# LayerNorm's weights and biases folded into the next modulation's columns

## The edit

Two further parameter columns per feature, `lng` and `lnb`, hold the weights and biases of five LayerNorms. `dve_ln` now computes `FM`, the next modulation's columns with them folded in: scale' = g * scale, shift' = b * scale + shift. The rows are transposed once they are normalized, without weights and biases, into PSUM banks 4 to 7 instead of 0 to 3. The weights and biases are applied to the rows in the next stage, by VectorE alone (`dve_ln_gain`), behind the transposes; GpSimd's share in them is gone. The low part of each stage's first weights goes from GpSimd to VectorE, at the end of `dve_hT`. After the last LayerNorm, VectorE applies weights and biases block by block, and each block is stored by itself.

```diff
-    def dve_ln(i, y_of, order=TILES, gated=None):
+    def dve_ln(i, y_of, order=TILES, gated=None, mod=None):
...
+        if mod:
+            sc, sh = mod
+            dve.tensor_tensor(FM[:, 0:8], prm("lng")[:, 8 * i:8 * i + 8], sc, ALU.mult).then_inc(d.up(), 1)
+            dve.tensor_tensor(FM[:, 8:16], prm("lnb")[:, 8 * i:8 * i + 8], sc, ALU.mult).then_inc(d.up(), 1)
+            dve.wait_ge(*d.now())
+            dve.tensor_tensor(FM[:, 8:16], FM[:, 8:16], sh, ALU.add).then_inc(d.up(), 1)
+        if i:
+            dve.wait_ge(*moved.now())
...
-            if k == 2:
-                dve.wait_ge(*scale.at(2))
-                dve.wait_ge(ln.sem, 32 * (i + 1))
-                dve.tensor_tensor(xs[:, tb, :], xs[:, tb, :], lng, ALU.mult).then_inc(d.up(), 1)
...
-        dve.wait_ge(*gain.at(1))
-        dve.tensor_tensor(xs[:, 0, :], xs[:, 0, :], lnb, ALU.add).then_inc(moved.up(), 1)
-        dve.wait_ge(*d.now())
-        dve.tensor_tensor(xs[:, 1, :], xs[:, 1, :], lnb, ALU.add).then_inc(moved.up(), 1)
+
+    def dve_ln_gain(i, after):
+
+        ln, moved = sg.of("ln_loaded", "ln_done")
+        dve.wait_ge(ln.sem, 32 * (i + 1))
+        for tb in range(2):
+            dve.wait_ge(*after(tb))
+            dve.tensor_tensor(xs[:, tb, :], xs[:, tb, :], lng, ALU.mult).then_inc(d.up(), 1)
+            dve.wait_ge(*d.now())
+            dve.tensor_tensor(xs[:, tb, :], xs[:, tb, :], lnb, ALU.add).then_inc(moved.up(), 1)
...
-    def pool_ln_gain(i):
-        ln, scale, gain = sg.of("ln_loaded", "ln_scaled", "ln_gain")
-        pool.wait_ge(*scale.at(1))
-        pool.wait_ge(ln.sem, 32 * (i + 1))
-        pool.tensor_tensor(xs[:, 0, :], xs[:, 0, :], lng, ALU.mult).then_inc(gain.up(), 1)
...
     def pe_turn():
-        moved, turned = sg.of("ln_done", "x_turned")
+        scale, turned = sg.of("ln_scaled", "x_turned")
         for tb in range(2):
-            pe.wait_ge(*moved.at(tb + 1))
+            pe.wait_ge(*scale.at(tb + 1))
             for c in range(8):
                 at = c % 2 * 256 + tb * 128
-                t = pe.transpose(PS[:, c // 2, at:at + 128], xs[:, tb, c * 128:(c + 1) * 128], ident)
+                t = pe.transpose(PS[:, 4 + c // 2, at:at + 128], xs[:, tb, c * 128:(c + 1) * 128], ident)
             t.then_inc(turned.up(), 1)
...
         def dve_route():
-            dve_hT(2 * layer, sc, sh, HH, HL)
+            dve_hT(2 * layer, HH, HL)
+            dve_lo(sp_, wq, 0, 0)
             for h in range(HEADS):
                 if h == 0:
                     dve_lo(sp_, wq, 1, 1)
+                    dve_ln_gain(2 * layer, turned_of(2 * layer))
...
         def pool_route():
-            pool_lo(sp_, wq, 0, 0)
...
     def dve_pool():
-        dve_hT(1, mod1[:, 8:16], mod1[:, 0:8], HH, HL)
-        for n in range(1, 4):
+        dve_hT(1, HH, HL)
+        for n in range(2):
+            dve_lo(pl, "pin", n, n)
+        dve_ln_gain(1, turned_of(1))
+        for n in range(2, 4):
             dve_lo(pl, "pin", n, n)
...
     def dve_moba():
-        dve_hT(3, mod2[0][:, 8:16], mod2[0][:, 0:8], HH, HL)
+        dve_hT(3, HH, HL)
+        dve_lo(mo, "min", 0, 0)
         dve_lo(mo, "min", 1, 1)
         for n in range(16):
             if n + 2 < 16:
                 dve_lo(mo, "min", n + 2, n + 2)
+            if n == 0:
+                dve_ln_gain(3, turned_of(3))
...
-        dve_hT(4, mod2[1][:, 8:16], mod2[1][:, 0:8], HH, HL)
+        dve_hT(4, HH, HL)
+        dve_lo(gd, "gin", 0, 0)
...
         dve_lo(gd, "gin", 1, 1)
+        dve_ln_gain(4, turned_of(4))
         dve.wait_ge(*zeros)
...
         dve_ln(5, lambda k: y.at(k + 1))
+        dve_ln_gain(5, lambda tb: sg["ln_scaled"].at(tb + 1))
...
-    sp.wait_ge(*sg["ln_done"].at(2))
-    sp.dma_start(out_d.rearrange("(t p) d -> p t d", p=128), xs).then_inc(stored, 16)
-    sp.wait_ge(stored, 16)
+    for tb in range(2):
+        sp.wait_ge(*sg["ln_done"].at(tb + 1))
+        sp.dma_start(out_d[tb * 128:(tb + 1) * 128, :], xs[:, tb, :]).then_inc(stored, 16)
+    sp.wait_ge(stored, 32)
```

More of the change, by code:

```diff
@@ L79 @@
 PRM = [("ab0", 48), ("ab1", 48), ("a20", 24), ("a21", 24),
-       ("sgub", 4), ("psc", 8), ("conv", 96)]
+       ("sgub", 4), ("psc", 8), ("conv", 96), ("lng", 40), ("lnb", 40)]
 ROWS = [("lam", 256), ("dng", 128), ("alog", 8), ("dt", 8), ("nw", 128), ("kept_end", 0), ("sg", 512), ("sb", 512)]
@@ L196, in build @@
     CR = sb("CR", 1024)
+    FM = sb("FM", 16)
     PS = nc.alloc_psum_tensor("PS", [128, 8, 512], F)
@@ L365, in pool_ln @@
     def pool_ln(i):
-        ln, = sg.of("ln_loaded")
+        ln, moved = sg.of("ln_loaded", "ln_done")
+        if i:
+            pool.wait_ge(*moved.now())
         for j in range(2):
@@ L376, in ln_parts @@
         return SM[:, 0:24], SM[:, 24:28], SM[:, 28:30], SM[:, 30:32]
-    def dve_ln(i, y_of, order=TILES, gated=None):
+    def dve_ln(i, y_of, order=TILES, gated=None, mod=None):
         st, mv, rs, nm = ln_parts()
-        gate, ln, var, sd, nrm, scale, gain, moved = sg.of(
-            "gate", "ln_loaded", "ln_var", "ln_sd", "ln_shift", "ln_scaled", "ln_gain", "ln_done")
+        gate, var, sd, nrm, moved = sg.of("gate", "ln_var", "ln_sd", "ln_shift", "ln_done")
+        if mod:
[4 more added lines that the diff above has]
+            dve.tensor_tensor(FM[:, 8:16], FM[:, 8:16], sh, ALU.add).then_inc(d.up(), 1)
+        if i:
+            dve.wait_ge(*moved.now())
         dve.wait_ge(*(gated or gate.at(1)))
@@ L420, in dve_ln, with turned_of @@
         normalize(late, 2)
-        dve.wait_ge(*gain.at(1))
-        dve.tensor_tensor(xs[:, 0, :], xs[:, 0, :], lnb, ALU.add).then_inc(moved.up(), 1)
-        dve.wait_ge(*d.now())
-        dve.tensor_tensor(xs[:, 1, :], xs[:, 1, :], lnb, ALU.add).then_inc(moved.up(), 1)
+    def dve_ln_gain(i, after):
+        ln, moved = sg.of("ln_loaded", "ln_done")
+        dve.wait_ge(ln.sem, 32 * (i + 1))
[4 more added lines that the diff above has]
+            dve.tensor_tensor(xs[:, tb, :], xs[:, tb, :], lnb, ALU.add).then_inc(moved.up(), 1)
+    def turned_of(i):
+        return lambda tb: (sg["x_turned"].sem, 2 * i + tb + 1)
     def act_ln():
@@ L443, in act_ln, with act_hT @@
         scaled(1)
-    def pool_ln_gain(i):
-        ln, scale, gain = sg.of("ln_loaded", "ln_scaled", "ln_gain")
-        pool.wait_ge(*scale.at(1))
-        pool.wait_ge(ln.sem, 32 * (i + 1))
-        pool.tensor_tensor(xs[:, 0, :], xs[:, 0, :], lng, ALU.mult).then_inc(gain.up(), 1)
     def pe_turn():
-        moved, turned = sg.of("ln_done", "x_turned")
+        scale, turned = sg.of("ln_scaled", "x_turned")
         for tb in range(2):
-            pe.wait_ge(*moved.at(tb + 1))
+            pe.wait_ge(*scale.at(tb + 1))
             for c in range(8):
                 at = c % 2 * 256 + tb * 128
-                t = pe.transpose(PS[:, c // 2, at:at + 128], xs[:, tb, c * 128:(c + 1) * 128], ident)
+                t = pe.transpose(PS[:, 4 + c // 2, at:at + 128], xs[:, tb, c * 128:(c + 1) * 128], ident)
             t.then_inc(turned.up(), 1)
-    def act_hT(i, sc, sh, HH):
+    def act_hT(i, HH):
+        sc, sh = FM[:, 0:8], FM[:, 8:16]
         turned, h_dve, h_hi = sg.of("x_turned", "h_dve", "h_hi")
@@ L468, in act_hT @@
                 for c in (2 * q, 2 * q + 1):
-                    act.activation(hT[:, c, :], PS[:, q, c % 2 * 256:c % 2 * 256 + 256], ACT.Identity,
+                    act.activation(hT[:, c, :], PS[:, 4 + q, c % 2 * 256:c % 2 * 256 + 256], ACT.Identity,
                                    bias=sh[:, c:c + 1], scale=sc[:, c:c + 1]).then_inc(a.up(), 1)
@@ L474, in act_hT, with dve_hT @@
             act.copy(HH[:, 2 * q:2 * q + 2, :], hT[:, 2 * q:2 * q + 2, :]).then_inc(h_hi.up(), 1)
-    def dve_hT(i, sc, sh, HH, HL):
+    def dve_hT(i, HH, HL):
+        sc, sh = FM[:, 0:8], FM[:, 8:16]
         turned, h_dve, h_hi, h_lo = sg.of("x_turned", "h_dve", "h_hi", "h_lo")
@@ L481, in dve_hT @@
                 c = 2 * q
-                dve.tensor_scalar(hT[:, c, :], PS[:, q, 0:256], sc[:, c:c + 1], sh[:, c:c + 1], ALU.mult, ALU.add)
+                dve.tensor_scalar(hT[:, c, :], PS[:, 4 + q, 0:256], sc[:, c:c + 1], sh[:, c:c + 1], ALU.mult, ALU.add)
                 c = 2 * q + 1
-                dve.tensor_scalar(hT[:, c, :], PS[:, q, 256:512], sc[:, c:c + 1], sh[:, c:c + 1],
+                dve.tensor_scalar(hT[:, c, :], PS[:, 4 + q, 256:512], sc[:, c:c + 1], sh[:, c:c + 1],
                                   ALU.mult, ALU.add).then_inc(h_dve.up(), 1)
@@ L967, in dve_about @@
         dve.wait_ge(fetched["x"], 16)
-        dve_ln(0, lambda k: read_done("about", 3 * (k // 2) + 2) if k % 2 else y.at(k // 2 + 1))
+        dve_ln(0, lambda k: read_done("about", 3 * (k // 2) + 2) if k % 2 else y.at(k // 2 + 1),
+               mod=(mod0[:, 32:40], mod0[:, 24:32]))
     def act_about():
@@ L983, in build @@
     act_about()
-    pool_ln_gain(0)
     pe_turn()
@@ L997, in build, with peer @@
     FIRST_ROWS = ["act" if q % 5 in (1, 3) else "dve" for q in range(NG)]
```

(43 more changed lines are left out.)

## The computation

```python
def layer_norm_2(x, g, b):
    xf = x.astype(jnp.float32)
    mu = jnp.mean(xf, axis=-1, keepdims=True)
    var = jnp.mean(jnp.square(xf - mu), axis=-1, keepdims=True)
    y = (xf - mu) * lax.rsqrt(var + LN_EPS)
    return (y * g.astype(jnp.float32) + b.astype(jnp.float32)).astype(x.dtype)

for i in range(DEPTH):
    mod = cs @ ada_w[i] + ada_b[i]
    shift, scale, gate = jnp.split(mod, 3, axis=-1)
    h = x * (1.0 + scale[:, None, :]) + shift[:, None, :]
    ...
    x = layer_norm_2(DEEPNORM_ALPHA * x + gate[:, None, :] * y, ln_g[i], ln_b[i])
```

## Baseline

| what | value |
| --- | --- |
| time, median of 3 runs | 2896.41 us (2895.5 to 2898.59) |
| the profiled execution: its time, its span | 2897.6 us, 2896.3 us |
| PE busy (TensorE matmul) | 2452.6 us, 85% of the span |
| DVE busy (VectorE) | 1945.8 us, 67% |
| ACT busy (ScalarE) | 1287.7 us, 44% |
| POOL busy (GpSimd) | 559.1 us, 19% |
| chain that ended last, by engine | PE 63%, DVE 20%, ACT 9%, issue 5% |
| mean granted TensorE clock | 0.935 |

### Profiler output for the unedited kernel

The page is one execution under the profiler, slowest core; times in us unless marked ns, Lnnn a source line. Parts: engine busy times, 40 slices in busy tenths (PEclk is TensorE's granted clock), DMA queues, the critical chain, the costliest instruction groups (busy, mean ns, idle before and its releaser), DMA issues.

```text
span 2896.3 us, 47425 instructions
## 1 busy us (share of the span) xinstructions
PE 2452.6 (85%) x18966; PEld 2203.6 (76%) x18966; DVE 1945.8 (67%) x3440; ACT 1287.7 (44%) x2151; POOL 559.1 (19%) x326
## 2 busy tenths in 40 slices
PE   0996769779999999986688799999999869767786
PEld 0994358779999999865587699999999649666785
DVE  7857379876666666554598866666666563456974
ACT  1234133764554455443435755554444334335313
POOL 1440035011111111001062021111111010022310
PEclk9997879989999999998899899999999989778898
DMA  7551224336666666543333266666666435122200
GB/s 278 190 204 64 73 102 146 102 137 214 214 213 216 217 218 218 208 163 102 117 131 117 88 218 219 218 214 214 215 217 222 171 114 178 59 97 102 88 1 15
DMA packets 64475, 456.00 MB, mean 157 GB/s; under 512 B 7136, under 2 KB 7264, under 8 KB 10752
## 3 DMA queue, kind: packets, MB, share of 16 engines
q1 hardware_dynamic: 60464, 438.40, 43.0%
q0 software_dynamic: 3792, 14.57, 1.4%
HBM read 451.89 MB, written 1.05 MB: 156 GB/s over the span
## 4 chain that ended last, share of the span: by engine, by line
PE 63%; DVE 20%; ACT 9%; issue 5%; POOL 1%; DMA 1%; PEldq 0%; PEld 0%; POOLq 0%; DVEq 0%; ACTq 0%
PE PS L289 62%; ACT rows L1314 2%; ACT HI L1384 2%; DVE h_part L488 1%; DVE Y L2110 1%; DVE route L1212 1%; DVE route L1209 1%; DVE route L1219 1%; DVE route L1205 1%; DVE Cl L1411 1%; POOL LO L522 1%; DVE TMP L327 1%; DVE route L1215 1%; ACT HI L1071 1%; DVE SM L872 1%
## 5 line engine op out<-in xcount | busy, mean ns | idle before, releaser
L289 PE MATMUL PS<-h_part,HI 128*128 128x256 f32 x4800 | 901.3, 289 | 61.1 <-ACT route L1172 26.2
L289 PEld LDWEIGHTS PS<-h_part,HI 128*128 128x128 f32 x4800 | 780.6, 196 | 82.1 <-issue 41.5
L289 PE MATMUL PS<-h_part,LO 128*128 128x256 f32 x2400 | 688.0, 287 | 0.0
L289 PEld LDWEIGHTS PS<-h_part,LO 128*128 128x128 f32 x2400 | 470.6, 196 | 0.0
L1340 POOL TENSOR_TENSOR TMP<-TMP,gT 128x512 f16<-128x512 f16 x192 | 227.9, 1187 | 1091.3 <-DVE TMP L1332 1091.3
L289 PE MATMUL PS<-HI,Ch 128*128 128x512 f32 x1024 | 340.5, 414 | 24.1 <-DVE Cl L1411 24.1
L1384 ACT CAST HI<-ring 128x1024 fp32r<-128x1024 f32 x256 | 268.3, 1049 | 195.4 <-PE PS L289 195.4
L1520 DVE TENSOR_TENSOR LO<-ring,HI 128x1024 fp32r<-128x1024 f32 x200 | 244.8, 1224 | 110.5 <-ACT HI L1384 105.5
L1508 DVE TENSOR_TENSOR LO<-ring,HI 128x1024 fp32r<-128x1024 f32 x200 | 244.9, 1225 | 109.3 <-ACT HI L1071 109.3
L289 PE MATMUL PS<-LO,Ch 128*128 128x512 f32 x1024 | 317.4, 391 | 0.0
L289 PE MATMUL PS<-HI,Cl 128*128 128x512 f32 x1024 | 316.6, 390 | 0.0
(11 more groups left out here) (363 smaller groups left out, 3897.2 us busy)
## 6 DMA issues: line engine op xcount, KB each, us to landing
ring<-w_uv SPq DMA_DIRECT2D x200, 1024.0 KB, 5.0
ring<-w_ada SPq DMA_DIRECT2D x48, 1024.0 KB, 6.1
ring<-w_up SPq DMA_DIRECT2D x28, 1024.0 KB, 4.8
ring<-w_down SPq DMA_DIRECT2D x28, 1024.0 KB, 4.8
ring<-w_ad SPq DMA_DIRECT2D x24, 1024.0 KB, 5.0
ring<-w_abin SPq DMA_DIRECT2D x16, 1024.0 KB, 4.9
ring<-w_wq SPq DMA_DIRECT2D x16, 1024.0 KB, 4.8
ring<-w_min SPq DMA_DIRECT2D x16, 1024.0 KB, 4.9
```

The costliest lines, as they stand in the source:

```text
L289: return pe.matmul(out, lhsT, rhs, start=start, stop=stop)
```

## Expected

TensorE was taken to stand idle at five stage borders while a chain of other engines works. Savings of 6.0 + 6.0 + 4.3 + 4.3 + 5 + 0.6 = 26 us gave 2870 us, range 2863 to 2879.

## Measured

Faster: a run takes 0.95% less time than it did.

The kernel now takes 2868.92 us (2868.11 to 2873.85), before 2897.5 us in the same comparison: a ratio of 0.9905, 95% interval 0.9888 to 0.9923. The forecast was 2870 us, range 2863 to 2879.

A forecast was written before the change was run, and what follows sets the result against it.

The forecast's parts named there:

- What the change removes at the borders: Five stage borders: 6.0 us each before expert stages, 4.3 each before pool and attention, 5 of 7 at delta.
- The weights and biases leave the path: Between last normalizing pass and second half of transposes: about 4.1 us saved at first border, some 3.6 behind expert stages.
- GpSimd holds VectorE up: Behind the transposes: two subtractions of h's low part take 5.27 us beside GpSimd; without it the stretch shrinks about 3.0.
- VectorE takes the weights itself for 2.29 us: After the last part of h: VectorE subtracts the first weights in 2.29 us, and TensorE waits for that.
- The passes have room, except in the delta stage: Before routing: four 1.21 us passes fit VectorE's 6.83 us wait; before delta's convolution VectorE is busier, 5 of 7 us counted.
- the forecast's way to a slower time: All five stages: 4.8 us passes and 2.29 us subtraction on VectorE's path, 5.27 not GpSimd's; 2911 us; slower 0.02.
- The end: End of the kernel: gains 0.6 us, since four passes on VectorE start earlier than three did.
- the turning: Transposes at each border: second half goes behind the ScalarE pass, about 4.1 us saved at the first, some 3.6 behind experts.

## Looking back

### Why the prediction was right

**What the change removes at the borders: right.** The forecast summed five borders, less what the passes cost in the delta stage, and the end to 26 us. The main cause of the faster kernel is that five stage borders, in which TensorE has nothing to do but transpose the rows, became shorter. From the last normalizing pass to the next stage's first product they took 99.54 us together before and 69.04 after, 30.5 us less, and the span fell by 29.4. Border by border it was 6.95, 4.92, 6.31, 4.92 and 7.40 us, where the forecast had 6.0, 4.3, 6.0, 4.3 and 7. Two parts make it up. With the fold alone, GpSimd keeping the first weights' low parts, the borders took 77.74 us, 21.8 less than before, and the kernel 2879.48 us. With the low parts moved to VectorE alone, weights and biases still in front of the transposes, they took 91.16 us, 8.4 less, and the kernel 2891.42 us. 21.8 + 8.4 = 30.2, so at the borders the two add up. The times do so less well, 18.5 and 6.6 us against 28.6 with both. With the fold alone the delta stage took 321.0 us from its first product to the end's last normalizing pass, against 318.2 with both and 316.0 before; what makes it longer there was not traced.

**The weights and biases leave the path: right, sized too small.** The forecast counted the distance from the end of the last normalizing pass to the end of the last bias add, 4.1 us at the first border and 3.6 behind an expert stage. From the start of that pass to the first modulation it was 376.44 - 368.32 = 8.12 us before and 372.01 - 368.75 = 3.26 us after: 4.9 us, and 4.1 behind the first expert stage. The first modulation of the kernel before:

```profile
376.44 0.54 DVE L482 TENSOR_SCALAR HT<-PS,MOD 128x256 f32<-128x256 f32 x1 [2.73 <-PEq L278]
```

The missing part is the transposes themselves. Before, the first eight began 1.1 us ahead of the last bias add's end, so part of them still stood in front of the second eight; after, they run beside ScalarE's second pass. The forecast moved the wait but left the queue behind it as it was.

**GpSimd holds VectorE up: right, and shown.** The forecast read the 5.27 us of two subtractions as VectorE waiting for GpSimd's 4.5 us subtraction, and took 3.0 us from it. That one such subtraction takes 0.69 us alone stands in the rows of the kernel before that follow:

```profile
385.68 0.69 DVE L488 TENSOR_TENSOR h_part<-HT,h_part 128x512 fp32r<-128x512 f32 x1 [0.69 <-ACT h_part L474]
387.25 0.69 DVE L488 TENSOR_TENSOR h_part<-HT,h_part 128x512 fp32r<-128x512 f32 x1 [0.88 <-ACT h_part L474]
```

The stretch from the first modulation to the last subtraction of h went from 11.50 to 8.50 us. That GpSimd is the cause was shown with its subtraction kept but put behind h's: all of VectorE's subtractions of h took 0.69 us, and the next VectorE subtraction to stand beside GpSimd's, one for the weights, was stretched from 2.29 to 4.01 us. The Trainium skill, SBUF — State Buffer, section "Who interferes with whom", says that a VectorE instruction with two SBUF inputs contends with a GpSimd instruction that reads SBUF, and that "Issue order, not op shape, decides who blocks." The traces agree: the instruction that started first kept its own length, and the other ended 0.5 to 2.2 us after it.

**VectorE takes the weights itself for 2.29 us: right.** It measured 2.28 us behind the last part of h, and the first product followed 0.15 us after. GpSimd's own subtraction took 4.49 us. The Trainium skill, GPSIMD Engine Reference, section "3.1 Elementwise — side-by-side cycle accounting", lists 4497 ns on GpSimd and 2293 ns on VectorE for a `tensor_tensor` add with N=2048 in fp32; the traces agree for this subtraction. At the two expert borders the move cost about 0.9 us and not 2.3: before, the first product had waited there 1.44 us past the last subtraction of h (387.94 to 389.38) for a copy on ScalarE. The forecast's 6.0 us at these borders needs this without saying it, since 4.1 + 3.0 - 2.29 alone is 4.8. With the low parts moved alone, the expert borders became 2.07 and 1.98 us shorter, those of the pool and block-attention stages 0.82 each.

**The passes have room, except in the delta stage: right, the size in part by luck.** With the four passes left out of the five inner LayerNorms, the kernel took 3.7 us less, and the delta stage 3.4 us less; the other four stages, each from its first product to the next border's last normalizing pass, kept their length within 0.04 us. So the forecast's way to a slower time, the passes on VectorE's path in all five stages, did not come about. In the delta stage the forecast had kept 5 us of 7; the border gave 7.4 and the stage took 2.2 back, 5.2 us in sum. The passes alone would have taken 3.4 back: 1.1 us of that came in again over the last 55 us of the stage, which ran at a granted clock of 0.91, against 0.87 over 56 us before. That clock was not forecast, and nothing shows that the change brought it.

**The end: sized too small.** The forecast gave 0.6 us for passes that start earlier. That part measured 0.4 us: from the start of the last normalizing pass to the last pass's end it was 5.2 us and is 4.8. It left out the store. One store of both blocks landed 4.0 us after its issue; in the kernel after, each half takes 2.7, and the first is issued ahead of the last pass (2861.8 against 2862.99). From the rows of the store's line, its issues and its time to landing:

```profile
L2496 SPq DMA_DIRECT2D out<-XS x2: 344/346/348, 2861.8 to 2864.2; - x2
...
DMA to landing us min/median/max: 2.7/2.7/2.7
```

From the start of the last normalizing pass to the last instruction the end is 1.9 us shorter, 7.4 instead of 9.3. No run changed the store alone; with the low parts moved alone, which keeps the one store and the old order of the passes, the end was 9.3 us.

**The rest.** The terms that were too small are the turning, some 0.5 to 0.8 us at each border, and the store, 1.3 us. They would give about 4 us more than the 26 forecast. Some of that was lost: the pool stage is 1.25 us longer than before, and not through the passes, since without them it is as long. In its last projection the granted clock was lower. The stretch of the kernel after: bounds and length, busy time of each engine, then the granted clock, the share of the DMA engines and GB/s:

```profile
1374.00:1387.00 13.00, 13.00 (x50) 10.60 (x51) 4.58 (x2) 3.00 (x3) 0.00 (x0) 0.87 0.63 238
```

The same stretch of the kernel before, in the same columns:

```profile
1386.00:1398.00 12.00, 11.93 (x53) 9.93 (x54) 4.58 (x2) 3.63 (x3) 0.00 (x0) 1.00 0.69 264
```

The first 48 products of that projection took 12.77 us, before 11.14 us. The block-attention stage is 1.07 us shorter, in part at a clock of 0.96 instead of 0.94 over its first 49 us. Why the clock was granted so in either place was not tried; these differences nearly cancel.

### What to carry to other kernels

A per-feature weight and bias in front of a transpose that is followed by a per-feature scale and shift can go into that scale and shift; what is still owed to the rows is then done in the next stage, where the engine waits anyway, and it is worth looking for that wait first. A helper engine that is off the path can still stretch an instruction on the path: an instruction in the trace that is several times as long as its twins may hold a wait that the trace does not name, and what runs beside it is the suspect, to be tried by moving it. Work put in series on the fast engine can be cheaper than the same work beside it on a slow one that holds it up: here 2.29 us in series bought back 3.0 us at each border, and at the two expert borders cost only 0.9.

### What the runs showed of the hardware

GpSimd's hold of VectorE takes a whole instruction at a time, and it meets whichever VectorE instruction of the kinds seen here comes up beside it: a subtraction of h, a pass, a step of the convolution. (Not all are held: in the kernel before, VectorE's statistics of 128x512 values kept their 0.69 us beside GpSimd's multiplication by the weights, from 2361.42 within 2360.83 to 2363.58 us.) In the delta stage of the kernel after it was one of the passes, 5.49 us against 1.22 for its twins. VectorE's timeline there:

```profile
2558.15 1.22 DVE L435 TENSOR_TENSOR XS<-XS,LN 128x1024 f32<-128x1024 f32 x1
2559.40 5.49 DVE L437 TENSOR_TENSOR XS<-XS,LN 128x1024 f32<-128x1024 f32 x1
2564.82 2.28 DVE L529 TENSOR_TENSOR LO<-ring,HI 128x2048 fp32r<-128x2048 f32 x1
```

GpSimd's timeline in the same stretch:

```profile
2558.40 5.42 POOL L535 TENSOR_TENSOR LO<-ring,HI 128x2048 fp32r<-128x2048 f32 x1 [25.16 <-ACT HI L523]
```

GpSimd's row begins inside a VectorE pass that started at 2558.15, and at 5.42 us is itself 0.9 us longer than the 4.49 us that such a subtraction took at the first border where weights and biases were folded but GpSimd kept the first weights: it waited first, then VectorE did. With the passes left out the same hold fell on the convolution, where two instructions that take 1.00 us together elsewhere took 5.23. VectorE's timeline of that kernel:

```profile
2559.46 5.23 DVE L2118 SCALAR_TENSOR_TENSOR Y<-cv,PR,Y 128x256 f32<-128x256 f32 x2
...
2565.51 1.00 DVE L2118 SCALAR_TENSOR_TENSOR Y<-cv,PR,Y 128x256 f32<-128x256 f32 x2
```

It was so in the kernel before as well:

```profile
2588.05 5.21 DVE L2110 SCALAR_TENSOR_TENSOR Y<-cv,PR,Y 128x256 f32<-128x256 f32 x2
```

So the 4.2 us belong to GpSimd's subtraction and not to the passes: the passes only decided which instruction met it, and their own cost in the delta part was the 3.4 us that leaving them out gave back. I had not expected that; I had taken the hold on the pass for a cost of the passes, and the kernel before already paid it.
